# Gates by tanh and a new order of the side products in a hybrid attention mixer

**Profiler page.** How to read it: one execution, slowest core, us unless ns; L and a number is a source line. 1 busy time by engine, 2 the same in 40 slices (tenths; PEclk the granted TensorE clock), 3 DMA queues, 4 the chain that set the end, 5 groups by cost and what they waited for, 6 DMA issues and landing times.

```text
span 1736.6 us, 21695 instructions
## 1 busy us (share of the span) xinstructions
PE 1620.6 (93%) x8238; PEld 1350.3 (78%) x8238; DVE 1238.9 (71%) x978; ACT 1043.5 (60%) x921; POOL 96.1 (6%) x68
## 2 busy tenths in 40 slices
PE   8978898999797899789999999999999999999994
PEld 8876686888697767578888888888888888888883
DVE  4454465454654455668888888898888888888985
ACT  4545444333345453357777777777777777777772
POOL 1021100000001220100000000000000000000000
PEclk8989998999898999899999999999999999999997
DMA  8521454554352224569999999999999999999990
GB/s 289 207 99 72 148 194 149 190 194 146 135 191 90 98 93 174 209 240 389 358 382 384 360 387 374 366 391 375 372 379 373 375 383 364 392 368 375 397 367 28
DMA packets 68814, 471.37 MB, mean 271 GB/s; under 512 B 8018, under 2 KB 8178, under 8 KB 14608
## 3 DMA queue, kind: packets, MB, share of 16 engines
q1 hardware_dynamic: 62784, 450.73, 68.3%
q0 software_dynamic: 5824, 19.73, 4.2%
q10 hardware_dynamic: 144, 0.07, 0.0%
HBM read 460.00 MB, written 10.49 MB: 271 GB/s over the span
## 4 chain that ended last, share of the span: by engine, by line
PE 86%; DVE 7%; ACT 4%; issue 2%; POOL 0%; DMA 0%; ACTq 0%; DVEq 0%; POOLq 0%
PE ps L637 27%; PE ps L638 26%; PE ps L639 26%; DVE lo L1895 1%; PE ps L1069 1%; ACT hi L1417 1%; PE ps L834 1%; PE ps L846 1%; PE ps L820 1%; ACT pbuf L1287 1%; ACT hi L1175 1%; DVE x L1784 1%; DVE x L1787 1%; DVE stats L1685 1%; DVE pbuf L1674 1%
## 5 line engine op out<-in xcount | busy, mean ns | idle before, releaser
L1895 DVE TENSOR_TENSOR lo<-raw,hi 128x2048 fp32r<-128x2048 f32 x335 | 763.1, 2291 | 114.3 <-ACT hi L1417 113.9
L1417 ACT ACTIVATE hi<-raw 128x2048 fp32r<-128x2048 f32 x333 | 636.8, 1917 | 127.4 <-PE ps L639 127.4
L637 PE MATMUL ps<-hi,yTh 128*128 128x512 f32 (+1 forms) x1024 | 393.7, 387 | 5.9 <-DVE lo L1895 3.3
L638 PE MATMUL ps<-lo,yTh 128*128 128x512 f32 (+1 forms) x1024 | 387.0, 381 | 0.0
L639 PE MATMUL ps<-hi,yTl 128*128 128x512 f32 (+1 forms) x1024 | 386.9, 380 | 0.0
L1517 DVE TENSOR_TENSOR lo<-raw,hi 128x2048 fp32r<-128x2048 f32 (+2 forms) x73 | 158.8, 2182 | 114.9 <-ACT hi L1175 113.5
L1175 ACT ACTIVATE hi<-raw 128x2048 fp32r<-128x2048 f32 (+2 forms) x95 | 174.3, 1841 | 92.6 <-PE ps L639 89.5
L637 PEld LDWEIGHTS ps<-hi,yTh 128*128 128x128 f32 (+1 forms) x1024 | 187.8, 183 | 45.7 <-DVE lo L1895 4.5
L639 PEld LDWEIGHTS ps<-hi,yTl 128*128 128x128 f32 (+1 forms) x1024 | 187.8, 183 | 39.1
L638 PEld LDWEIGHTS ps<-lo,yTh 128*128 128x128 f32 (+1 forms) x1024 | 187.9, 184 | 35.6
L637 PE MATMUL ps<-hi,hTh 128*128 128x512 f32 x536 | 211.2, 394 | 3.3 <-DVE hTl L1918 1.8
(11 more groups left out here) (222 smaller groups left out, 1450.6 us busy)
## 6 DMA issues: line engine op xcount, KB each, us to landing
raw<-in_expert_stream SPq DMA_DIRECT2D x336, 1024.0 KB, 7.2
raw<-in_stream SPq DMA_DIRECT2D x87, 1024.0 KB, 4.8
raw<-in_stream SPq DMA_DIRECT2D x4, 576.0 KB, 10.7
lng<-in_ln_g POOLq DMA_DIRECT2D x4, 512.0 KB, 4.4
lng<-in_ln_b POOLq DMA_DIRECT2D x4, 512.0 KB, 5.4
raw<-in_stream SPq DMA_DIRECT2D x4, 512.0 KB, 3.3
acc_rows<-qk POOLq DMA_DIRECT2D x2, 1024.0 KB, 10.5
bias_rows<-ptb POOLq DMA_DIRECT2D x1, 1536.0 KB, 36.3
```

The costliest lines, as they stand in the source:

```text
L637: pe.matmul(out, stat_h, mov_h, start=start, stop=False, skip_group_check=True)
L638: pe.matmul(out, stat_h, mov_l, start=False, stop=False, skip_group_check=True)
L1417: act.activation(hi[:, unit.n % CONV, :], raw[:, unit.n % RAW, :], ACT.Copy).then_inc(S.hi_ready, 1)
L1895: dve.tensor_tensor(lo[:, s, :], raw[:, unit.n % RAW, :], hi[:, s, :].bitcast(F32), ALU.subtract).then_inc(S.lo_ready, 1)
```

**Timings so far.**

| what | value |
|---|---|
| time, median of 3 | 1736.38 us (1735.32 to 1736.65) |
| the profiled execution's own time | 1738.38 us |
| its span | 1736.6 us, mean granted TensorE clock 0.959 |
| TensorE busy | 1620.6 us, 93% |
| VectorE busy | 1238.9 us, 71% |
| ScalarE busy | 1043.5 us, 60% |
| function table loads of ScalarE at L1256, L1324, L1287, L1266 | 2, 4, 8, 2, of 1283 ns each |
| waits of TensorE, 60 to 240 us (in the first mixer) | 7 waits, 23.0 us |
| waits of TensorE, 480 to 690 us (in the second mixer) | 7 waits, 23.2 us |

**Reference program.**

```python
def hybrid_mixer(x, w_in, cmp_pe, cmp_w1, cmp_w2, f_bias, w_nsa_br, w_fox_br, w_o, rel_bias):
    proj = x @ w_in
    nsa_q, nsa_kv, nsa_g, fox_qkv, fox_f, merge_g = jnp.split(proj, offsets, axis=-1)
    ...
    gates = jax.nn.sigmoid(nsa_g).reshape(B, S, NSA_KV_HEADS, NSA_GROUP, 3)
    y_nsa = nsa_attention(q, k_c, v_c, k_s, v_s, k_w, v_w, gates, rel_bias)   # 8 heads, three softmaxes each
    fq, fk, fv = [a.reshape(B, S, FOX_HEADS, HEAD_DIM) for a in jnp.split(fox_qkv, 3, axis=-1)]
    log_f = jax.nn.log_sigmoid(fox_f.astype(jnp.float32) + f_bias.astype(jnp.float32))
    y_fox = forgetting_attention(fq, fk, fv, log_f)      # scores + cumsum(log_f) of query - of key
    g_nsa, g_fox = jnp.split(jax.nn.sigmoid(merge_g), 2, axis=-1)
    merged = g_nsa * (y_nsa @ w_nsa_br) + g_fox * (y_fox @ w_fox_br)
    return merged @ w_o

def reference(x, ...):
    for layer in range(DEPTH):
        h = hybrid_mixer(x, ...)
        x = layer_norm(DN_ALPHA * x + h, ln1_g[layer], ln1_b[layer])
        ...                                              # dense or expert feed-forward, a second norm
    return x
```

**Patch.**

- Every sigmoid of ScalarE becomes `tanh(x / 2)`. For the attention's gates VectorE then computes `0.5 * t + 0.5`. The merge gates are used as `(t + 1) * product`, in one VectorE instruction, and the missing factor 0.5 is applied when `merged` is split into its high and low parts.
- The side products are counted so that a step takes two halves throughout; before, steps 3 and 7 took one. "cumulate" is no longer one of them, and has its own place in the bank that the values of an odd step use. The forgetting gates' logarithm (Exp and Ln on ScalarE) moves from step 0 to step 2, and its cumulative sum from step 2 to step 4.
- The last merge gate's product (`gate1_later`) is made in bank pair 2 (banks 4 and 5), half of it in step 11 and before, the rest right behind the attention's steps. Before, it came behind the first product of the merge stage.
- The second half of the first branch product goes to banks 6 and 7. The merge stage's transposes use banks 2 and 3, then 4 and 5. The order of the stream of weights changes with it.
- TensorE issues the scores of step 0 and the side products before it waits for `keys_set`; VectorE skips one conversion ahead of `factors(1)` in step 0, and multiplies the branch product with its gate before `out_lo` and `scores` of step 9, not after.

```diff
-        SIDE = (("values", 4), ("queries", 4), ("cumulate", 0), ("keys", 4),
-                ("gate0", 4), ("gate1", 4), ("nsa_out", 2), ("gate0_later", 4))
+        SIDE = (("values", 4), ("queries", 4), ("keys", 4),
+                ("gate0", 4), ("gate1", 4), ("nsa_out", 2), ("gate0_later", 4), ("gate1_later", 4))
-        CUM_AT = 2
+        LOGF_AT = 2
+        CUM_AT = 4
-            return min(BEFORE + 2 * (u + 1) - (u >= 3) - (u >= 7), sum(n for _, n in SIDE))
+            return min(BEFORE + 2 * (u + 1), sum(n for _, n in SIDE))
...
 # TensorE, after the attention
+                claim(0)
                 branch(1, 0)
-                project([(ps[:, t, :], t, 0, 512, True) for t in range(2)], 0, 2)
+                step[0].n += 1
+                branch(0, 6)
                 pe.wait_ge(merged_set, 2 * L + 1)
-                turn_half(merged, 4, 0).then_inc(turned, 1)
-                for g in range(2):
-                    branch(g, 1 - g)
+                claim(1)
+                turn_half(merged, 2, 0).then_inc(turned, 1)
+                claim(0)
+                branch(1, 0)
+                step[0].n += 1
...
 # TensorE, side products and the attention's start
+                    pe.wait_ge(s_taken, a0 + N_ATT)
+                    yield from project_halves([(ps[:, 4 + t, :], t, 0, 512, True) for t in range(2)], None, 2)
                 work = side()
-                pe.wait_ge(keys_set, 2 * (L + 1))
+                claim(1)
                 pe.wait_ge(vc_set, L + 1)
                 scores(0)
...
                 pe.wait_ge(pct_set, L + 1)
+                pe.wait_ge(keys_set, 2 * (L + 1))
...
                     if u == CUM_AT:
-                        claim(1)
+                        pe.wait_ge(y_lo, a0 + CUM_AT)
                         pe.wait_ge(logf_set, L + 1)
...
 # ScalarE
-                act.activation(gates[:, :, :], ..., ACT.Sigmoid).then_inc(keys_set, 1)
+                act.activation(gates[:, :, :], ..., ACT.Tanh, scale=0.5).then_inc(keys_set, 1)
...
-                            act.activation(sig[g], ps[:, 2:4, :], ACT.Sigmoid).then_inc(sig_set, 1)
+                            act.activation(sig[g], ps[:, 2:4, :], ACT.Tanh, scale=0.5).then_inc(sig_set, 1)
...
-                    if u == 0:
+                    if u == LOGF_AT:
                         act.wait_ge(logits_set, L + 1)
                         act.activation(logf[:, 1, :, :], ..., ACT.Exp, scale=-1.0).then_inc(lexp_set, 1)
...
 # VectorE
+                link(dve.tensor_scalar(gates[:, :, :], gates[:, :, :], 0.5, 0.5, ALU.mult, ALU.add))
...
+            def gated(to, src):
+                return dve.scalar_tensor_tensor(to, to, 1.0, src, ALU.add, ALU.mult)
...
                 for u in range(N_ATT):
+                    if ("nsa_out", 11) in side_ended(u - 1):
+                        projected(s0 + 11)
+                        dve.wait_ge(sig_set, 4 * L + 1)
+                        link(gated(sig[0], ps[:, 2:4, :]))
+                        dve.nop().then_inc(pair_free[1], 1)
                     if u:
                         out_lo(u - 1)
                     if u + 1 < N_ATT:
                         scores(u + 1)
...
-                    if u == 1:
+                    if u == LOGF_AT + 1:
                         dve.wait_ge(lln_set, L + 1)
...
-                    if ("nsa_out", 11) in side_ended(u - 1):
-                        ...
                     at = 2 * (s0 + max(halves_done(u - 2), BEFORE) // 2 + CONV)
-                    convert_halves(at - 1)
+                    if u:
+                        convert_halves(at - 1)
                     if u + 1 < N_ATT:
                         factors(u + 1)
                     convert_halves(at)
```

More of the change, by code:

```diff
@@ L139, in plan_mixer @@
     for half in range(2):
[L140 to L143, removed]
         if half == 0:
-            out += w_in((C_MERGE + 512, 512))
-        out += plan_cols("w_fox_branch", (L,), cols, 4)
+            for g in range(2):
+                out += w_in((C_MERGE + g * D, 512))
+            out += plan_cols("w_nsa_branch", (L,), ((0, 512),), 4)
+            for g in range(2):
+                out += w_in((C_MERGE + g * D + 512, 512))
+            out += plan_cols("w_fox_branch", (L,), ((0, 512),), 4)
+        else:
+            out += plan_cols("w_nsa_branch", (L,), ((512, 512),), 4)
+            out += plan_cols("w_fox_branch", (L,), ((512, 512),), 4)
     return out + [("w_out", (L,), h * KD // 2, KD // 2, ((half * 512, 512),)) for h in range(2) for half in range(2)]
@@ L324, in hybrid_kernel @@
             sem("cbias_full"))
-        kcv_full, cscores_full = sem("kcv_full"), sem("cscores_full")
+        kcv_full, cscores_full, cum_full = sem("kcv_full"), sem("cscores_full"), sem("cum_full")
         turned, split_hi, split_lo = sem("turned"), sem("split_hi"), sem("split_lo")
@@ L442, in att_out @@
             return (slice(None), slice(k, k + n), slice(t * P, (t + 1) * P)), n * P
-        SIDE = (("values", 4), ("queries", 4), ("cumulate", 0), ("keys", 4),
-                ("gate0", 4), ("gate1", 4), ("nsa_out", 2), ("gate0_later", 4))
+        SIDE = (("values", 4), ("queries", 4), ("keys", 4),
+                ("gate0", 4), ("gate1", 4), ("nsa_out", 2), ("gate0_later", 4), ("gate1_later", 4))
         ROWS = 2 * P + NG + FH
         BEFORE = 4
-        CUM_AT = 2
+        LOGF_AT = 2
+        CUM_AT = 4
         PRE = 8
+        C_AT = 384
         def halves_done(u):
@@ L647, in project_halves @@
             def project_halves(outs, pair, k_units, second=None):
-                claim(pair)
+                if pair is not None:
+                    claim(pair)
                 k = 0
@@ L669, in project_halves @@
                     used(mm)
-                    if un == k_units - 1:
+                    if un == k_units - 1 and pair is not None:
                         step[pair].n += 1
@@ L761, in mixer, with branch @@
                 attention(L)
-                def branch(g, pt):
-                    claim(pt)
+                def branch(g, b):
                     nk, wh, wl = next_unit()
@@ L769, in branch @@
                             k = 4 * g + j
-                            mm = three(ps[:, 2 * pt + t, :], yTh[:, k, t * P:(t + 1) * P],
+                            mm = three(ps[:, b + t, :], yTh[:, k, t * P:(t + 1) * P],
                                        yTl[:, k, t * P:(t + 1) * P], wh[:, j, :], wl[:, j, :], j == 0, j == nk - 1)
                     used(mm)
-                    step[pt].n += 1
+                claim(0)
                 branch(1, 0)
-                project([(ps[:, t, :], t, 0, 512, True) for t in range(2)], 0, 2)
+                step[0].n += 1
+                branch(0, 6)
                 pe.wait_ge(merged_set, 2 * L + 1)
-                turn_half(merged, 4, 0).then_inc(turned, 1)
-                for g in range(2):
-                    branch(g, 1 - g)
+                claim(1)
[3 more added lines that the diff above has]
+                step[0].n += 1
                 for h in range(2):
@@ L785, in mixer @@
                         pt = 1 - half
[L786 to L790, removed]
+                        pe.wait_ge(split_lo, NSPLIT * L + 3 + h)
+                        if h == 0 and half:
+                            claim(0)
                         nk, wh, wl = next_unit()
@@ L802, in mixer @@
                             pe.wait_ge(merged_set, 2 * (L + 1))
-                            turn_half(merged, 6, 4).then_inc(turned, 1)
+                            turn_half(merged, 4, 4).then_inc(turned, 1)
                 for pt in range(2):
@@ L936, in attention @@
                             for j in range(t + 1):
-                                mm = pe.matmul(ps[:, 2, t * FH:(t + 1) * FH], tri[:, (t - j) * P:(t - j + 1) * P],
-                                               logf[:, 2, j, :], start=(t == 0), stop=(j == t), skip_group_check=True)
-                        full(mm, 1)
+                                mm = pe.matmul(ps[:, (CUM_AT + 1) % 2, C_AT + t * FH:C_AT + (t + 1) * FH],
+                                               tri[:, (t - j) * P:(t - j + 1) * P], logf[:, 2, j, :],
+                                               start=(t == 0), stop=(j == t), skip_group_check=True)
+                        mm.then_inc(cum_full, 1)
                     halves = halves_done(u) - halves_done(u - 1)
@@ L1191, in _, with split_turned @@
             splits = Tally()
-            def split_turned(half, b):
+            def split_turned(half, b, scale=1.0):
                 splits.n += 1
@@ L1197, in split_turned @@
                 act.activation(xTh[:, 4 * half:4 * half + 4, :].rearrange("p a b -> p (a b)"),
-                               ps[:, b:b + 2, :].rearrange("p a b -> p (a b)"), ACT.Copy).then_inc(split_hi, 1)
+                               ps[:, b:b + 2, :].rearrange("p a b -> p (a b)"), ACT.Copy, scale=scale)\
+                   .then_inc(split_hi, 1)
```

(54 more changed lines are left out.)

**After the run.** Run time went down by 3.3%.

The changed kernel takes 1681.20 us (median of 4, 1678.79 to 1682.74) against 1736.52 us of the kernel before (median of 4). The ratio is 0.9674, with a 95% interval of 0.9663 to 0.9686: 55.3 us faster.

What follows compares the result with a forecast made beforehand. TensorE was taken to set the pace in the mixers, losing time in a few long waits. Per mixer 17.5 us of waits plus 8 of clock less 4 of new waits gave 21.5, 43 for both: 1693 us, between 1674 and 1713.

Steps and rivals of the forecast that it cites:

- TensorE's waits pass to the end: Time saved in the two mixers should pass to the end, since TensorE is busy almost throughout what follows.
- The 7.3 us for the probabilities: Wait before the first turned probabilities, put down to factors behind conversions behind ScalarE's logarithm; 1 us expected to be left.
- The 2.2 us at the keys: TensorE's wait at the keys in a mixer; 2.2 us, expected to go nearly whole.
- The gate's 5.0 us: Wait behind a gate's sigmoid; to go nearly whole, as the product ends with its step and tanh needs no load.
- The 3.9 us for the gated product: Wait behind the gated product in a mixer; to go nearly whole, as the product is now ahead of the scores.
- The sizes of the waits: Per mixer, 20.1 us in waits, of which 17.5 us counted as gained, against 4 us of new small waits.
- The 4 us of new waits: Per mixer, from the logarithm in step 2 and steps whose probabilities' chain is as long as TensorE's work.
- The clock: Low granted clock after long waits loses nearly 3 us of matmuls a place; three places give 8 us a mixer.
- The way to the slower side: Tanh needs its own table, step 2's logarithm holds back chains, steps wait 2 us, clock low: 1742 us; slower 0.03.

**Why the prediction was right.**

The main cause of the 55.3 us: TensorE set the pace in both mixers, and the new order of the work took its waits there away. Seven kinds of wait, 45.8 us over both mixers, went whole and 8.5 us of new ones came, and the same 8238 matmuls took 1602.8 us in place of 1620.6 us, as the clock fell less often behind the waits. With three parts of the order alone undone (one half unit less in steps 3 and 7, the conversion and logarithm back in step 0, the gated product back behind the scores on VectorE) the kernel took 1715.35 us, so these three carry 34.2 us of the gain. The forecast was 43 us (1693 us), the range 1674 to 1713 us.

- **TensorE's waits pass to the end.** The prediction held that time saved in the mixers is saved at the end. It is: 37.9 us less idle time and 17.8 us less busy time make up the 55.7 us between the spans.
- **The 7.3 us for the probabilities shrink to 1 us.** The way of it was right: VectorE made the factors behind conversions, and these waited for ScalarE's logarithm. With that order put back the kernel took 1694.1 us, and the wait was back with 7.2 us in the second mixer. But the prediction called it the wait for the first turned probabilities, and it is that for step 1's, which went whole. In the first mixer the undone order gave 3.4 us at step 1 beside 3.2 us at step 0.
- **The 2.2 us at the keys go.** They did, by the scores of step 0 issued ahead of the wait. In the first mixer nothing of it was left 15 us later: TensorE waited 3.7 us for the probabilities of step 0, whose factors still stand behind a conversion on VectorE, and turned them at 77.12 us where before it was 77.22 us. No run put the earlier scores back alone, or moved that conversion.
- **The gate's 5.0 us go, for two reasons.** Here one step failed. The product's ending with its step was said to help, and so was tanh. The first is what does it: with one half unit less in steps 3 and 7 the kernel took 1699.4 us, and waits of 3.6 and 1.3 us stood again in each mixer. Tanh gave nothing: with all sigmoids put back, and 14 table loads of 1.28 us with them, the changed kernel took 1681.4 us. In the old order tanh alone gave 8.5 us (1728.0 us), and its 5.0 us wait fell to 3.6 us. In the new order the loads lie in time that ScalarE has to spare.
- **The 3.9 us for the gated product go because it stands ahead of the scores.** Right: with the half units less in steps 3 and 7 and the product in its new place there was no such wait. The whole steps shorten it too: with the old place alone put back it was 2.1 us, and the time 1687.3 us.
- **The sizes of the waits.** The prediction gained 17.5 us of waits a mixer and gave 4 us to new ones, a net of 13.5 us. It was 18.65 us ((45.8 - 8.5) / 2). The gain was sized too small: 22.9 us went a mixer, as waits of 1.5 us behind the forgetting keys and 1.4 us at the merge were left out, and nothing stayed of the others, where 2.6 us had been kept back. The 4 us of new waits came in size (8.5 us over both mixers), but only in part where they were looked for: 3.7 us stand at step 0 of the first mixer and 1.7 us at step 11 of each, and none that the trace puts down to the logarithm in step 2. This term carries 10.3 of the 12.3 us that the forecast fell short.
- **The clock.** 8 us a mixer were forecast from three places, 8.9 us were measured (17.8 / 2). The sum is close, the places are not the whole of it: with the three parts undone and their waits back, busy time rose by only 7.3 us over both mixers (1610.1 us), not by 16. The other 10.5 us came with the rest of the change, whose waits were short ones (keys, cumulative sum, merge) or shortened by a table load. The runs don't split them further, so that the closeness of the 8 us is in part luck.
- **The way to the slower side did not come.** It had tanh load a table of its own and each step wait 2 us on its chain. Tanh needed no load beside exp, and of the 24 steps of the attention only three wait over 0.5 us for their probabilities: step 0 of the first mixer by 3.7 us, and step 11 of both by 1.7 us.

What stays open: the 21.2 us between the kernel with three parts undone and the kernel before (1736.52 less 1715.35). The earlier scores of step 0, the later cumulative sum, the last gate's product in banks of its own and the new order of the merge stage were not tried one by one. The trace with the three parts undone shows the waits of 4.7 us at the keys, 3.3 us for the cumulative sum and 2.7 us at the merge gone, and those behind the gates at 7.1 us in place of 10.0 us, as with tanh alone. The cause of the 1.7 us at step 11 was not looked for.

**What to carry to other kernels.**

Where one set of PSUM banks is handed from product to product between the steps of a pipeline, let each product end where the reader's program next comes by: products that ended in the middle of a step cost 3.6 us and 1.3 us of waiting in each mixer, and the cure was to give every step two halves. Put what releases the bottleneck engine (factors, a gated product) ahead of conversions and scores in the other engines' programs, in every step: the conversion left ahead of the factors of step 0 took back what the earlier scores had gained in the first mixer. Count a long wait of TensorE higher than its length, as its matmuls run slower after it: where 8 us or more of idle time came or went, the busy time that went with it was 0.3 to 0.5 of that. Fewer table loads are worth something only where ScalarE is the last to be waited for: the same 14 loads were worth 8.5 us in one order and nothing in the other.

**What the runs showed of the hardware.**

- The granted clock fell behind waits as short as 1.7 us: in the kernel before it was 0.77 and 0.89 in the two stretches of 5 us at and behind the 1.7 us wait at 106.89 us, and with the gated product back behind the scores it was 0.82 and 0.84 at and behind one of 2.1 us. Behind a 7.2 us wait it was 0.52 over 10 us, with the conversion and the logarithm back in step 0. It was not so behind each: in the changed kernel the 1.7 us wait before step 11 left the clock at 1.00. Idle time and busy time differed together by 37.9 and 17.8 us for the whole change, by 8.8 and 3.3 us for the conversion and the logarithm put back in step 0, by 12.1 and 4.0 us for one half unit less in steps 3 and 7, and by 25.4 and 7.3 us for three parts of the order undone together. The small ones scatter: 2.3 and 2.9 us for the gated product put back behind the scores, 5.1 and 0.4 us for tanh in the old order. The Trainium skill, "TensorE: Matmul & The Clock Gate", section "HAM oscillation — how this bites in real kernels", describes products that start at the lower clock after long waits for DMA. The stretch behind the 7.2 us wait agrees, with a wait for a semaphore in place of DMA.
- GpSimd's scaling of the probabilities (128 x 1024) took 2.8 us in step 1 of both mixers with the old order of step 0, where VectorE converted and added beside it all the time, and 1.9 us in the changed kernel, where VectorE stood idle for the first 1.1 us of it. The times of this engine are rough, and that VectorE is the cause was not tested by itself.
